# Another way to the reciprocal root in the normalisations of a two-block transformer kernel: Sqrt, a reciprocal and a Newton step in place of Abs_reciprocal_sqrt and a Newton step

**Profile.** How to read it: one execution, slowest core, us unless ns; L and a number is a source line. 1 busy time by engine, 2 the same in 40 slices (tenths; PEclk the granted TensorE clock), 3 DMA queues, 4 the chain that set the end, 5 groups by cost and what they waited for, 6 DMA issues and landing times.

```text
span 3647.8 us, 56528 instructions
## 1 busy us (share of the span) xinstructions
PE 3357.4 (92%) x24411; PEld 3080.7 (84%) x24411; DVE 2337.5 (64%) x2986; ACT 1849.9 (51%) x2198; POOL 0.2 (0%) x4
## 2 busy tenths in 40 slices
PE   7979999989689899999999999898799979998798
PEld 7968989989689799999999999775577869974598
DVE  6756655567566588888888888534465545555354
ACT  5454444445544377777776776423444434434343
POOL 0000000000000000000000000000000000000000
PEclk9989999999899899999999999997799989999899
DMA  6423455444234599899899998323224355411253
GB/s 248 163 86 114 171 211 193 173 162 152 93 116 171 200 372 352 330 353 349 329 360 336 342 360 324 129 78 127 104 87 157 127 198 184 174 59 58 93 185 116
DMA packets 102671, 723.49 MB, mean 198 GB/s; under 512 B 11664, under 2 KB 13328, under 8 KB 16528
## 3 DMA queue, kind: packets, MB, share of 16 engines
q1 hardware_dynamic: 102416, 719.80, 53.2%
HBM read 718.71 MB, written 1.05 MB: 197 GB/s over the span
## 4 chain that ended last, share of the span: by engine, by line
PE 80%; DVE 9%; ACT 6%; DMA 3%; issue 1%; SPq 0%; DVEq 0%; ACTq 0%
PE PS L1361 14%; PE PS L1362 13%; PE PS L1363 13%; PE PS L1314 6%; PE PS L1312 6%; PE PS L1313 6%; DVE WL L2064 3%; PE PS L1618 3%; PE PS L1616 3%; PE PS L1617 3%; ACT WH L1680 3%; PE PS L1428 3%; PE PS L1457 2%; DMA RAW<-in_ffn_w 1%; PE PS L1391 1%
## 5 line engine op out<-in xcount | busy, mean ns | idle before, releaser
L2064 DVE TENSOR_TENSOR WL<-RAW,WH 128x2048 fp32r<-128x2048 f32 (+3 forms) x428 | 962.9, 2252 | 646.7 <-ACT WH L1680 641.5
L1680 ACT ACTIVATE WH<-RAW 128x2048 fp32r<-128x2048 f32 (+3 forms) x428 | 802.7, 1878 | 270.3 <-PE PS L1363 182.0
L1361 PE MATMUL PS<-PH,WH 128*128 128x256 f32 x2464 | 715.5, 290 | 34.8 <-DVE PL L2236 11.1
L1362 PE MATMUL PS<-PL,WH 128*128 128x256 f32 x2464 | 700.9, 284 | 0.0
L1363 PE MATMUL PS<-PH,WL 128*128 128x256 f32 x2464 | 700.7, 284 | 0.0
L2064 DVE TENSOR_TENSOR WL<-F,WH 128x2048 fp32r<-128x2048 f32 x210 | 481.2, 2292 | 87.5 <-ACT WH L1680 86.5
L1361 PE MATMUL PS<-HPH,WH 128*128 128x256 f32 (+1 forms) x1648 | 496.9, 302 | 41.7 <-DVE WL L2064 27.1
L1361 PEld LDWEIGHTS PS<-PH,WH 128*128 128x128 f32 x2464 | 475.3, 193 | 43.8 <-issue 29.8
L1362 PE MATMUL PS<-HPL,WH 128*128 128x256 f32 (+1 forms) x1648 | 482.4, 293 | 0.0
L1363 PE MATMUL PS<-HPH,WL 128*128 128x256 f32 (+1 forms) x1648 | 482.3, 293 | 0.0
L1362 PEld LDWEIGHTS PS<-PL,WH 128*128 128x128 f32 x2464 | 475.2, 193 | 1.3
(11 more groups left out here) (379 smaller groups left out, 5158.4 us busy)
## 6 DMA issues: line engine op xcount, KB each, us to landing
F<-in_moe_w SPq DMA_DIRECT2D x210, 1024.0 KB, 5.1
RAW<-in_ffn_w SPq DMA_DIRECT2D x130, 1024.0 KB, 4.8
RAW<-in_moe_w SPq DMA_DIRECT2D x126, 1024.0 KB, 4.9
RAW<-in_w_in SPq DMA_DIRECT2D x64, 1024.0 KB, 4.8
F<-in_ada_w SPq DMA_DIRECT2D x18, 1024.0 KB, 11.2
RAW<-in_ada_w SPq DMA_DIRECT2D x18, 1024.0 KB, 5.9
RAW<-in_w_kv SPq DMA_DIRECT2D x16, 1024.0 KB, 4.7
RAW<-in_w_in_ab SPq DMA_DIRECT2D x12, 1024.0 KB, 4.9
```

Of the source, the lines that this page charges most:

```text
L1361: T_.matmul(out, lh, rh, start=first, stop=False)
L1362: T_.matmul(out, lh, rl, start=False, stop=False)
L1680: S.activation(mem["WH"][:, t.s % NHL, 0:m], v.raws[t.slot][:, 0:m], ACT.Copy).then_inc(*ac.done("w_hi", t.s))
L2064: V.tensor_tensor(mem["WL"][:, t.s % NHL, 0:m], v.raws[t.slot][:, 0:m], mem["WH"][:, t.s % NHL, 0:m].bitcast(F32), sub).then_inc(*dv.done( ...
```

**Old kernel.**

- median of 3 runs: 3648.0 us (3638.29 to 3649.55)
- profiled execution: its time, its span: 3649.55 us, 3647.8 us
- TensorE matmul busy: 3357.4 us (92%)
- TensorE weight load busy: 3080.7 us (84%)
- VectorE busy: 2337.5 us (64%)
- ScalarE busy: 1849.9 us (51%)
- chain that ended last, by engine: PE 80%, DVE 9%, ACT 6%, DMA 3%
- mean granted TensorE clock: 0.952 of full speed

**Task.**

```python
def rms_norm(x, g):                      # first block: mixer, memory, FFN and last norms
    y = x * lax.rsqrt(jnp.mean(x * x, axis=-1, keepdims=True) + EPS)
    return y * g
# mlstm_branch, per head (4 heads x 2 layers):
    h = h * lax.rsqrt(jnp.mean(h * h, axis=-1, keepdims=True) + EPS)
# second block: rmsnorm on x and on the context ahead of each mixer and FFN (then shift and scale),
# and the same again on the output of each differential attention head (diff_out)
...
```

**Change tried.** In the three places that call `rstd`, ScalarE now writes the square root of the mean instead of its reciprocal root. `rstd` takes the reciprocal of that on VectorE and makes the Newton step from it, in five operations where there were three.

```diff
     def nmid(name):
         ac.wait_ge("norm_m", name)
-        S.activation(mem["R"][:, 1, :], mem["R"][:, 0, :], ACT.Abs_reciprocal_sqrt).then_inc(*ac.done("norm_s", name))
+        S.activation(mem["R"][:, 1, :], mem["R"][:, 0, :], ACT.Sqrt).then_inc(*ac.done("norm_s", name))
...
-        S.activation(t[:, 0:T], t[:, T:2 * T], ACT.Abs_reciprocal_sqrt).then_inc(*ac.done("sub_s", name))
+        S.activation(t[:, 0:T], t[:, T:2 * T], ACT.Sqrt).then_inc(*ac.done("sub_s", name))
...
-            S.activation(W[:, 1, :], W[:, 0, :], ACT.Abs_reciprocal_sqrt).then_inc(*ac.done("ml_s", l, hd))
+            S.activation(W[:, 1, :], W[:, 0, :], ACT.Sqrt).then_inc(*ac.done("ml_s", l, hd))
...
     def rstd(m, y, u):
 
-        dv.turn(V.tensor_tensor(u, y, y, mult))
-        dv.turn(V.scalar_tensor_tensor(u, u, -0.5, m, mult, mult))
-        dv.turn(V.scalar_tensor_tensor(y, u, 1.5, y, add, mult))
+        dv.turn(V.reciprocal(u, y))
+        dv.turn(V.tensor_tensor(y, u, u, mult))
+        dv.turn(V.tensor_tensor(y, y, m, mult))
+        dv.turn(V.tensor_scalar(y, y, -0.5, 1.5, mult, add))
+        dv.turn(V.tensor_tensor(y, y, u, mult))
```

**Forecast.** TensorE, busy 92% of the span and 80% of the chain, was taken to set the end nearly everywhere. Norms at 22 us and attention outputs at 4 us summed to about 25 us more, 3673 us, range 3659 to 3689.

**After the run.** The edit cost 1.4% of the run time.

The changed kernel takes 3696.39 us (median of 4 runs, 3688.53 to 3697.51) against 3644.76 us for the kernel before: 51.6 us more, a ratio of 1.0138 with a 95% interval of 1.0115 to 1.0161.

A forecast was written before the change was run, and what follows sets the result against it.

The forecast's parts named there:

- the cost of one step: VectorE in each `rstd`: 1.28 us of operations become 3.32 us, with two more waits 2.1 us longer.
- 10 or 11 norms in full: Norms whose longer step TensorE waits for, with no consumers' matmuls to hide behind: 22 us in all.
- six waits of TensorE for a scaled result: TensorE visibly waits six times for a norm's scaled result; part of the count of 10 or 11 norms.
- The case against a slowdown: ScalarE's root shares its 1.28 us table load with a neighbouring function; some 18 loads go, 23 us back, 3650 us.
- the mLSTM heads cost nothing: Around the mLSTM heads TensorE is busy throughout, so those eight longer steps should cost nothing.
- two of eight attention outputs: Two of the eight attention outputs cost their longer step, 4 us together.
- no term for the clock: Whole kernel: the sum of about 25 us holds norms and attention outputs only; the granted clock is not mentioned.

**Why the time came out 23 us above the forecast.**

**The main cause.** The change makes each of 31 Newton steps 2.1 us longer on VectorE (1.28 us became 3.32 us of operations, the reciprocal alone 1.753), and TensorE stands idle longer behind 18 of them: 10 of 15 norms, 4 of 8 mLSTM heads, 4 of 8 attention outputs, 35 us of new idle time. The rest of the 51.6 us, some 16 us, comes with a lower granted clock of TensorE in a typical execution; a part of it is shown to follow the new gaps, the rest is worked out below. With ScalarE left as before and only VectorE held for the added time the kernel took 3698.7 us, as the changed one does (3696.4 us), and ScalarE is busy for 1849.9 us before and after the change: no part of the loss comes from its function, as far as these times tell (to some 10 us).

**Right: the cost of one step.** The forecast put 2.1 us on each from the rows of a reciprocal and a tensor product elsewhere in the kernel. In the trace after, the step runs from 353.56 to 357.05 us, 3.49 us, where it took 1.37 us before: 2.12 us.

**Right in size, by luck in the count: the norms.** 10 or 11 norms in full, 22 us, were forecast; ten cost 19 us of idle TensorE, and with the norms alone lengthened the trace has 18.3 us more. But six waits of TensorE for a scaled result were taken for six norms, to which the first, the last and two between the blocks were added. The six waits belong to three norms: two to the first one (at 18.9 and 20.2 us), which was so counted again, one to the norm used at 512.3 us, and three (2311.9 to 2314.9 us) to a norm whose Newton step had ended at 2286.0 us, where the longest wait was 2.9 us before and 3.1 after. Five of the ten norms that cost time were named by this reading. The other five hold TensorE at waits that it did not look at, one of them through rows of another stage that VectorE makes behind the Newton step.

**Right: no help from tables.** The case against a slowdown was that a shared table saves loads of 1.28 us. The loads at the three lines stayed at 22. The Trainium skill, "ScalarE: Activation LUTs", section on table sets, says that tables are loaded as named sets and advises to batch calls by set; here the count agrees with two functions that each needed their own loads among the same neighbours, and each load took 1.283 us in both kernels.

**Wrong: the mLSTM heads cost nothing.** The forecast looked at TensorE, which is 100% busy around the heads, and concluded that their steps hide. A full TensorE in the trace before says that it does not wait there yet, not by how much. VectorE does its work in a fixed order, and the Newton steps of the first pair of heads stand ahead of the decay rows of the second pair, from which an operand of its next matmuls is made. With 4.2 us more in front of them TensorE stood for 3.9 us in each layer, 7.7 us, so there had been only some 0.3 us to spare (an estimate, 4.2 less 3.9); with the heads alone lengthened the kernel lost 9.8 us (5.8 to 13.9). With only the later pair lengthened, behind which no such rows stand, that gap did not appear (1.0 us of waiting in each layer did, further on) and the kernel took 3645.9 us against 3644.4. The second pair's rows also lie in the first pair's buffers, so another order alone would not have freed them.

**Wrong: two of eight attention outputs.** Four count, in two pairs of 4.2 us, 8.5 us instead of 4; with those outputs alone lengthened the kernel lost 9.1 us (5.1 to 12.8). One pair holds its own output product. The other holds hidden rows of a feed-forward that read nothing of these outputs and come later in VectorE's order.

**Wrong: no term for the clock.** The forecast counted idle time only. At the mLSTM the trace shows what follows a gap: after 3.9 us of waiting the granted clock fell from full to half (2.4 to 1.2 GHz), and eight matmul records that take 1.89 us took 3.20. This came at both gaps in each of the three traced kernels that have them, and in none of the others. With matmuls nobody needs put into the gap it stayed at full, and the records took 1.89 us again; the time of the whole kernel (9.5 us over the kernel before, against 9.8 without them) was too coarse to show the 3.6 us that this gives back. The Trainium skill, "TensorE: Matmul & The Clock Gate", section on the clock gate, says that a monitor sets the clock "based on how busy the PE has been recently"; the trace agrees, with these 1.89 and 3.20 us. Behind a new wait of 4.2 us in a feed-forward the matmuls took another 2.1 us in the three traces that have it. With 1.8 us in each of two layers of the mLSTM these three gaps make 5.7 us.

Over the whole kernel the size of this term is worked out, not isolated. The mean granted clock was 0.9527 in 23 executions of the kernel before and 0.9468 in nine of the changed one. Among those 23 alone the time falls by 2.4 us for each 0.001 of clock, so 0.0059 is worth 14 us; with 35 us of waiting that makes 50 us, and 51.6 were measured. In the typical trace of the run that held VectorE alone, the same matmuls took 20.3 us longer at a clock of 0.943 against 0.952. Which stage gives the part beyond the 5.7 us stays open. At other places the traces differ without a cause in the change: at a wait of some 1.0 us at 2341 us, alike in the five kernels that leave the norms as they were, the matmuls behind took 1.5 us longer in two traces and not in the other three.

**What to carry to other kernels.**

Before an operation on a side engine is called hidden, look past its reader: list what stands behind it in that engine's order, and ask how late each of those may come before the bottleneck waits, since a busy share of 100% is no measure of slack. Where the bottleneck is TensorE, price a new gap as the gap and the slower matmuls behind it: here 3.9 us of waiting were followed by 1.8 us more for the same matmuls, and 4.2 us by 2.1.

**What the runs showed of the hardware.**

- At a gap of 3.8 to 3.9 us in otherwise dense matmuls the granted clock fell from 1.00 to half, in both layers and in all three traces that had it; with the gap filled to 0.23 us it did not fall.
- A reciprocal on VectorE takes 1.753 us for 128x256 in f32, a product of two tiles of that size 0.425 us and a tensor-scalar 0.294 us: the reciprocal makes most of the 2.1 us.
- The mean granted clock of one kernel on an otherwise same run varied from 0.950 to 0.957 over 23 executions, and the time with it, from 3635.1 to 3655.1 us; the profile of a single execution of the changed kernel showed nothing of a clock effect of some 15 us.
